# Storing the dense expert tables by half groups in a two-layer PEER decoder kernel

## The diff under test

In memory, u is laid out by layer, group and half, each half one contiguous block of 128 partitions x 2 x 8 x 128; v is stored a second time by layer, group and half of the columns, each 128 x 4 x 512, and the dense loads read that copy. The gather goes on reading `peer_v` and `peer_u_rows`. The tiles `v_raw`, `v_high` and `v_low` take the order (half, chunk, 512) in place of (chunk, 1024). The number of instructions and of loads in the program is as before.

```diff
+def group_half(table, layer, n, r):
+    if isinstance(n, int):
+        return table[layer, n, r]
+    return table[layer, ds(n, 1), r].squeeze(0)
...
-                        sp.dma_start(ur[:, half], a["peer_u"][layer, group, :, half]).then_inc(peer(f"{stage}_u_in{r}"), 16)
+                        sp.dma_start(ur[:, half], group_half(a["peer_u"], layer, group, r)).then_inc(peer(f"{stage}_u_in{r}"), 16)
...
-                     self.a["peer_u"][self.layer, NG_FULL + self.first + n, :, H * r:H * r + H]).then_inc(self.u_in[r], 16)
+                     group_half(self.a["peer_u"], self.layer, NG_FULL + self.first + n, r)).then_inc(self.u_in[r], 16)
...
-        vr = sb(ctx, "v_raw", [P, EC, D_MODEL])
-        vh = sb(ctx, "v_high", [P, EC, D_MODEL], F32R)
-        vl = sb(ctx, "v_low", [P, EC, D_MODEL], F32R)
+        vr = sb(ctx, "v_raw", [P, 2, EC, 512])
+        vh = sb(ctx, "v_high", [P, 2, EC, 512], F32R)
+        vl = sb(ctx, "v_low", [P, 2, EC, 512], F32R)
...
-                        sp.dma_start(ur[:, H * r:H * r + H], a["peer_u"][layer, n, :, H * r:H * r + H]).then_inc(u_in[r], 16)
+                        sp.dma_start(ur[:, H * r:H * r + H], group_half(a["peer_u"], layer, n, r)).then_inc(u_in[r], 16)
...
-                    sp.dma_start(vr[:, :, cols(r)], a["peer_v"][layer, :, ds(n * EC, EC), cols(r)]).then_inc(v_in[r], 16)
+                    sp.dma_start(vr[:, r], group_half(a["peer_v_groups"], layer, n, r)).then_inc(v_in[r], 16)
...
-                                                  (vh[:, c, cols(r)], vl[:, c, cols(r)]), first and c == 0, False)
+                                                  (vh[:, r, c, :], vl[:, r, c, :]), first and c == 0, False)
...
-                        A(vh[:, c:c + 2, cols(r)], vr[:, c:c + 2, cols(r)], ACT.Copy).then_inc(v_high, 1)
+                        A(vh[:, r, c:c + 2, :], vr[:, r, c:c + 2, :], ACT.Copy).then_inc(v_high, 1)
...
-                        V.tensor_tensor(vl[:, c:c + 2, cols(r)], vr[:, c:c + 2, cols(r)], as_f32(vh[:, c:c + 2, cols(r)]),
+                        V.tensor_tensor(vl[:, r, c:c + 2, :], vr[:, r, c:c + 2, :], as_f32(vh[:, r, c:c + 2, :]),
                                         ALU.subtract).then_inc(v_low, 1)
...
-        "peer_u": _layout(i["peer_u"], (L, P, NG, EC, KT, P), (0, 2, 5, 3, 4, 1)),
+        "peer_u": _layout(i["peer_u"], (L, P, NG, 2, EC // 2, KT, P), (0, 2, 3, 6, 4, 5, 1)),
+        "peer_v_groups": _layout(i["peer_v"], (L, P, NG, EC, 2, 512), (0, 2, 4, 1, 3, 5)),
         "peer_v": _layout(i["peer_v"], (L, P, P, D_MODEL), (0, 1, 2, 3)),
```

More of the change, by code:

```diff
@@ L1868, in experts_stage @@
         next_high, next_low = (v.rearrange("p (k n) -> p k n", n=512) for v in first_block[1:])
-        def cols(r):
-            return slice(r * 512, (r + 1) * 512)
         def made_in(n, c):
@@ L2007, in output_by_tile @@
                                 mm = matmul_split(nc, bank[2 * t + 2 + r][:], (wh[:, b, c, tok], wl[:, b, c, tok]),
-                                                  (vh[:, c, cols(r)], vl[:, c, cols(r)]), False, c == EC - 1)
+                                                  (vh[:, r, c, :], vl[:, r, c, :]), False, c == EC - 1)
                             mm.then_inc(y_done, 1)
```

## The computation

```python
def peer_ffn(x, wq, keys, u_tab, v_tab):
    ...                       # per token and head: top 16 of 16384 experts, eidx, and their softmax, gate
    def blk(args):
        xb, eb, gb = args
        hidden = jax.nn.gelu(jnp.einsum('td,thkd->thk', xb, u_tab[eb]))
        return jnp.einsum('thk,thkd->td', gb * hidden, v_tab[eb])
```

## Where the time went without the edit

| | before |
|---|---|
| median of 3 executions | 3744.32 us (3743.65 to 3744.59) |
| span of the profiled execution | 3746.7 us |
| TensorE matmul (PE) busy | 3679.5 us (98%) |
| VectorE (DVE) busy | 2775.3 us (74%) |
| ScalarE (ACT) busy | 1489.4 us (40%) |
| GpSimd (POOL) busy | 1020.9 us (27%) |
| DMA | 860.20 MB in 323830 packets, 298433 of them under 8 KB |
| mean granted TensorE clock | 0.996 of full speed |

### Profiler output for the unedited kernel

How to read it: one execution, slowest core, us unless ns; L and a number is a source line. 1 busy time by engine, 2 the same in 40 slices (tenths; PEclk the granted TensorE clock), 3 DMA queues, 4 the chain that set the end, 5 groups by cost and what they waited for, 6 DMA issues and landing times. The chain is left out here.

```text
span 3746.7 us, 53812 instructions
## 1 busy us (share of the span) xinstructions
PE 3679.5 (98%) x20266; PEld 3263.1 (87%) x20266; DVE 2775.3 (74%) x4663; ACT 1489.4 (40%) x2178; POOL 1020.9 (27%) x654
## 2 busy tenths in 40 slices
PE   9999999999999999999999999999999999999999
PEld 7878888999999999888888787889999999998887
DVE  5256635499988888898762665365999798888997
ACT  2254522344663333333322545233447633333332
POOL 1000000264005555554100000003640056555541
PEclk9999999999999999999999999999999999999999
DMA  4312423254689999999732225243537899999996
GB/s 157 118 61 72 172 84 141 110 187 159 217 257 375 364 360 337 358 410 387 304 130 95 75 67 172 76 148 114 202 144 234 275 371 363 356 347 349 407 389 240
DMA packets 323830, 860.20 MB, mean 230 GB/s; under 512 B 21057, under 2 KB 119361, under 8 KB 298433
## 3 DMA queue, kind: packets, MB, share of 16 engines
q1 hardware_dynamic: 249920, 589.39, 43.9%
q0 software_dynamic: 73728, 268.47, 18.7%
HBM read 763.41 MB, written 94.37 MB: 229 GB/s over the span
## 5 line engine op out<-in xcount | busy, mean ns | idle before, releaser
L97 PE MATMUL bank<-xT_low,u_high 128*128 128x384 f32 (+1 forms) x2144 | 731.9, 341 | 15.5 <-DVEq L2111 9.5
L99 PE MATMUL bank<-xT_high,u_low 128*128 128x384 f32 (+1 forms) x2144 | 725.3, 338 | 0.0
L98 PE MATMUL bank<-xT_high,u_high 128*128 128x384 f32 (+1 forms) x2144 | 725.1, 338 | 0.0
L97 PE MATMUL bank<-v_low,w_high 128*128 128x512 f32 x1536 | 598.5, 390 | 2.8 <-DVE v_low L2138 2.7
L98 PE MATMUL bank<-v_high,w_high 128*128 128x512 f32 x1536 | 598.1, 389 | 0.0
L99 PE MATMUL bank<-v_high,w_low 128*128 128x512 f32 x1536 | 598.1, 389 | 0.0
L1332 POOL DMA_INDIRECT far_rows<-peer_u_rows_dram,far_index x256 | 370.8, 1448 | 690.0 <-DVE far_dots L1338 637.4
L1264 POOL TENSOR_TENSOR u_low<-merged,u_high 128x1024 fp32r<-128x1024 f32 x96 | 244.3, 2559 | 1091.2 <-ACT u_high L1259 1091.2
L1332 POOL DMA_INDIRECT far_rows<-peer_v_dram,far_index x256 | 387.2, 1513 | 340.6 <-DVE x_far L1356 291.5
L2050 ACT ACTIVATE v_high<-v_raw 128x1024 fp32r<-128x1024 f32 x256 | 257.2, 1052 | 451.0 <-PE bank L99 386.9
L97 PEld LDWEIGHTS bank<-xT_low,u_high 128*128 128x128 f32 x2144 | 405.4, 189 | 22.6 <-DVEq L2111 10.1
(11 more groups left out here) (453 smaller groups left out, 6776.9 us busy)
## 6 DMA issues: line engine op xcount, KB each, us to landing
merged<-peer_u_dram SPq DMA_DIRECT2D x128, 1024.0 KB, 6.1
v_raw<-peer_v_dram SPq DMA_DIRECT2D x128, 1024.0 KB
gates_scratch<-stage SPq DMA_DIRECT2D x24, 2048.0 KB, 8.6
G<-gates_scratch SPq DMA_DIRECT2D x64, 768.0 KB
hidden_scratch<-ahead_hid SPq DMA_DIRECT2D x72, 384.0 KB, 5.3
hid<-hidden_scratch SPq DMA_DIRECT2D x36, 768.0 KB
mg_raw<-w_merge_dram SPq DMA_DIRECT2D x28, 768.0 KB, 4.2
merged<-w_in_dram SPq DMA_DIRECT2D x20, 1024.0 KB, 6.1
```

What stands on the lines that cost most here:

```text
L97: nc.tensor.matmul(out, lh, rl, start=first, stop=False)
L98: nc.tensor.matmul(out, lh, rh, start=False, stop=False)
L99: return nc.tensor.matmul(out, ll, rh, start=False, stop=last)
```

## Timing with the edit

Change in run time: +0.52%.

| | before | after |
|---|---|---|
| median of 4 executions | 3744.28 us (3743.65 to 3744.59) | 3765.88 us (3763.22 to 3768.06) |
| ratio to before, 95% interval | 1 | 1.0052 [1.004, 1.0065] |
| span of the profiled execution | 3746.7 us | 3762.3 us (its own time 3764.05 us) |
| TensorE busy | 3679.5 us | 3682.7 us |
| VectorE busy | 2775.3 us | 2776.3 us |

The kernel became slower by 0.52%, 21.6 us. The bytes moved are the same, 860.20 MB, in 49153 fewer packets: 65536 packets of 2 KB for v became 16384 of 8 KB.

What follows compares the result with a forecast made beforehand. TensorE was taken to bound the expert stages; at most 2.7 us of v_low, about 1 us of u_low and a few us of late gathers, against delayed gathers, gave 2 us off: 3742 us, range 3733 to 3751 us.

Steps and rivals of the forecast that it cites:

- TensorE sets the pace: Expert stages: TensorE busy 249.67 and 249.85 of 250 us; of ScalarE's 59.1 us waiting for v only 2.7 us reaches TensorE.
- no change: Whole kernel: time within 0.2% of before, given a chance of 0.66.
- The DMA engines spend less time on v: Loads of v: four 2 KB pieces per partition become one 8 KB run, so the DMA engines should spend less time.
- The splits keep 1047 and 1218 ns: Split instructions: still 1024 elements each, so the same 1047 and 1218 ns expected.
- u changes nothing: Loads of u: still 8 KB per partition, only their halves now lie together.
- The sum: Whole kernel: at most 2.7 us v_low, about 1 us u_low, few us late gathers, against delayed gathers; 2 us taken off.
- The strongest way to the other side: Gather of far rows: larger v packets delay it, VectorE splits v late, about 20 us lost, 3765 us; no separate chance.
- two of three groups in the second half of a stage: Expert stages, both layers: one VectorE wait 4 us longer in each such group, half reaching TensorE, about 20 us.
- the chain: Chain of waits cited for the slower case: VectorE said to stand 10.39, 8.62, 8.74 us in single waits for gathers.
- A chance of 0.15: Whole kernel: the chance given to being slower by over 0.2%.

## Review

### Why the prediction was wrong

The main cause of the 21.6 us (ratio 1.0052 [1.004, 1.0065]) is the size of v's DMA packets, by way of the gather of far rows. With v in 8 KB runs the time was 3765.88 us where they form one block and 3764.7 us where they lie 512 KB apart; with the same block read in 4 KB pieces it was 3752.4 us, in 2 KB pieces 3748.78 us, the last not to be told from the kernel before (ratio 1.0004 [0.9994, 1.0014]). With the gathers left out and all 8 KB loads kept it was 3741.06 us. (The kernel before, measured again beside these runs, had medians of 3747.48 and 3746.54 us; against the first the loss is 17 to 18 us rather than 21.6.)

- *TensorE sets the pace, so what v's loads cost matters little.* Right as a description of the kernel before, wrong as a step to "no change". TensorE was busy because VectorE was ahead by little: in a group of the second layer VectorE took 29.22 us where TensorE took 33.03. The change made it 32.38 us, and VectorE, late from the change of stages, could no longer catch up. Four stops of TensorE of 3.0 to 4.0 us followed, three of them with 3.4 us at a granted clock of 0.51 behind them. I read the share of the limiting engine and did not ask how much slack the engine that feeds it had.
- *The DMA engines spend less time on v, and its loads come earlier.* Right: 65536 packets of 84 ns became 16384 of 309 ns, 8% less time, ScalarE's waits for v fell from 59.1 to 8.8 us, TensorE's for v_low from 2.7 to 0.7 us. But the gain was paid by the gather. In the half-microsecond slices from 1500 to 1740 us in which both gather and v packets ran, the packet records, each packet's bytes spread over its time, give the gather 214 of 395 GB/s before and 170 of 406 after, 54% and 42%. Counted in the same way it had 55% beside one block in 2 KB pieces, 47% beside 4 KB pieces and 41% beside 8 KB runs 512 KB apart. The two streams share full engines; what v gained, the gather lost.
- *The splits keep 1047 and 1218 ns.* Right, both medians are the same to the nanosecond, with the new tile order too.
- *u changes nothing.* Right: with the layout of u alone changed the ratio was 0.9998 [0.9988, 1.0008].
- *The sum: 2.7 us of v_low, 1 us of u_low and a few us of late gathers, against gathers delayed in turn; 2 us off.* This is the step that failed. I gave the delayed gathers no size of their own and set them off against a few microseconds of gain. The gain was there but small: 2.0 us of v_low, while the 1.2 us of u_low belonged to an earlier stage and stayed. The delayed gathers cost 14.0 us more of TensorE's waits for u_low (the low part of u, which VectorE splits off) and hid (the hidden values), so that its waits in the expert stages rose by 12.0 us, from 3.3 to 15.3 us. With 3.2 us more of busy time, which the three stretches at half clock more than cover (about 4.7 us by an estimate), these are 15.2 of the 15.6 us between the profiled spans.
- *The strongest way to the other side: larger v packets keep the gather waiting, VectorE splits late, 3765 us.* The mechanism is what happened; that the time was met within 1 us is luck. Its sum does not come out: two of three groups in the second half of a stage of 32, in both layers, are about 21 groups, and 21 waits of 4 us, half of them felt, give 43 us, not 20. The way there differed as well: the stops were four and stood where VectorE had no slack, early in the passes over the far rows of u and again over those of v; and TensorE waited for u_low and hid, not for v_low. I had also misread the chain: 10.39, 8.62 and 8.74 us are the lengths of gathers on it, not waits of VectorE, whose longest single wait for far rows was 3.1 us before. A chance of 0.15 was still too small: gathers of 8 to 10 us on the chain, DMA engines at a share of 0.94 to 0.99 and v packets that grow fourfold all stood in the rows of before.

What stays open is the rule by which the engines take turns. With whole packets in strict turn, 4 KB against 2 KB would give the gather 67%, against 8 KB 33%; the measured 54% and 42% move the same way by less, but in such slices one of the two may have had packets for a part only. And u in 2 KB pieces did not help (3762.0 us): its loads are issued only behind the waits for the gather. Whether larger packets of u cost anything beside other gathers was not shown.

### What to carry to other kernels

Where DMA engines are full and two streams share them, larger packets of one stream can take bandwidth from the other, as here from 54% to 42%. So first ask which of the two somebody is waiting for, and be slow to enlarge the packets of the one that can wait. A limiting engine at 98% says nothing of how near the engines behind it are to becoming the limit: compare the time per group of each before calling a transfer free. When a faster load lands in a wait that was off the path (59.1 us of ScalarE here), look for who pays. A total can hide it: VectorE's waits for far rows grew by 4.1 us in all, and the kernel lost 15.6 us in the same pair of profiles.

### What the runs showed of the hardware

- Packets of 2, 4 and 8 KB took 84, 159 and 309 ns (medians of the packet records), 24.4 to 26.5 bytes per ns: the largest were 9% more efficient than the smallest, so on full engines there was little to win.
- The typical gather landed no later beside 8 KB packets (median 7.4 us, against 7.7 with v in 2 KB packets), only the latest did: 10.8 and 11.3 us beside 2 KB packets of v, 12.5 beside 4 KB, 14.3 and 14.5 beside 8 KB. The wait of an engine that takes rows in order goes by the latest.
- 8 KB runs in one 1 MB block and the same runs 512 KB apart took the same time within the noise, 3765.88 us (3763.22 to 3768.06) and 3764.7 us (3761.71 to 3771.78).
- A stop of TensorE of 3.3 to 4.0 us was followed by 3.4 us at a granted clock of 0.51 in three cases (2.4 to 1.2 GHz); the one of 3.0 us was not. At the lower clock matmuls of 384 columns started 0.32 us apart in place of 0.17.
